# Last two factors of a triangular inverse by doubling: narrower products, in place, with one identity product per head half

## The diff under test

Level 4 changes only columns 16 to 63 of each 64x64 product, level 5 only columns 32 to 63. The two levels now compute, and cast, those columns alone: 48 and 32 of 64. The cast goes back into the buffer that holds the product so far (XQ[0]), where the other columns stay; before, the levels alternated between two buffers. The identity's matmul is now one for each half over all 8 chunks (384 and 256 columns, ahead of the power's matmuls, which add to it), where there were 16 of 64 columns. VectorE waits, before it writes AR of a head, until the "rt" step of two heads earlier has been read out. The order of the steps is the same.

```diff
--- before.py
+++ after.py
@@ -30,6 +30,7 @@
 RINGS = {"z": [0, 1, 3, 4, 2, 5, 6, 7], "m": [4, 3, 2, 5, 6, 1, 0, 7], "p": [6, 5, 2, 4, 3, 1, 0, 7], "c": [7, 0, 1, 2, 3, 4, 5, 6], "mg": [0, 1, 2, 3, 4, 5, 6, 7]}
 NW = 6
 NWO = 11
+FIRST = {0: 0, 4: 16, 5: 32}
 TILES = [8, 0, 1, 2, 3, 4, 5, 6, 7]
 THIRDS = [slice(0, 347), slice(347, 694), slice(694, 2 * PT + NS)]
 
@@ -1128,19 +1129,21 @@
                     if lev == 4:
                         pe.wait_ge(*emptied(("lx", p, hp, 3, 1)))
                 pe.wait_ge(*room(st))
-                xin, y = (MSB if lev == 0 else XQ[lev % 2]), YL[lev % 2]
+                xin, y = (MSB if lev == 0 else XQ[lev % 2 if lev < 4 else 0]), YL[lev % 2]
                 if 1 <= lev <= 3:
                     for ch, r in both(4, g * 4):
                         o = ps(st)[r, :].rearrange("p (w a m) -> p w a m", w=2, m=64)[:, :, ch - g * 4, :]
                         pe.matmul(o, lhsT=y[r, ch, :], rhs=xin[r, :, ch, :], start=True, stop=False)
                         i = pe.matmul(o[:, 1, :], lhsT=ident_b[r, r], rhs=xin[r, 1, ch, :], start=False, stop=True)
                 else:
+                    f = FIRST[lev]
+                    x = ps(st)[:, 0:NCH * (64 - f)].rearrange("p (a m) -> p a m", m=64 - f)
+                    if lev:
+                        for r in ROWS:
+                            pe.matmul(x[r], lhsT=ident_b[r, r], rhs=xin[r, 1, :, f:64], start=True, stop=False)
                     for ch, r in both():
-                        o = ps(st)[r, ch * 64:(ch + 1) * 64]
-                        w = 0 if lev == 0 else 1
-                        i = pe.matmul(o, lhsT=y[r, ch, :], rhs=xin[r, w, ch, :], start=True, stop=not w)
-                        if w:
-                            i = pe.matmul(o, lhsT=ident_b[r, r], rhs=xin[r, 1, ch, :], start=False, stop=True)
+                        i = pe.matmul(x[r, ch, :], lhsT=y[r, ch, :], rhs=xin[r, 1 if lev else 0, ch, f:64], start=not lev,
+                                      stop=not lev or ch == NCH - 1)
                 i.then_inc(fill(st), 1)
             elif k == "ly":
                 hp, lev = st[2:]
@@ -1451,9 +1454,12 @@
                 if 1 <= lev <= 3:
                     act.copy(out=o[:, :, g * 4:(g + 1) * 4, :],
                              in_=ps(st)[:].rearrange("p (w a m) -> p w a m", w=2, m=64)).then_inc(empty(st), 1)
+                elif lev == 0:
+                    act.copy(out=o[:, 0, :, :], in_=ps(st)[:].rearrange("p (a m) -> p a m", m=64)).then_inc(empty(st), 1)
                 else:
-                    act.copy(out=o[:, 0 if lev == 0 else 1, :, :],
-                             in_=ps(st)[:].rearrange("p (a m) -> p a m", m=64)).then_inc(empty(st), 1)
+                    f = FIRST[lev]
+                    act.copy(out=XQ[0][:, 1, :, f:64], in_=ps(st)[:, 0:NCH * (64 - f)].rearrange("p (a m) -> p a m", m=64 - f)).then_inc(
+                        empty(st), 1)
             elif k == "ly":
                 act.wait_ge(*filled(st))
                 act.copy(out=YL[(st[3] + 1) % 2], in_=ps(st)[:].rearrange("p (a m) -> p a m", m=64)).then_inc(empty(st), 1)
@@ -1772,6 +1778,8 @@
                 dve.wait_ge(s("ep"), n + 1)
                 dve.wait_ge(s("bv"), n + 1)
                 dve.wait_ge(s("km"), n + 1)
+                if n >= 2 and FULL[before(p, hp, 2)[0]]:
+                    dve.wait_ge(*emptied(("rt",) + before(p, hp, 2)))
                 dve.tensor_tensor(out=AR[:, :, 0:64], in0=c3(T2), in1=EPt[:, :, 0:64], op=ALU.mult)
                 if full:
                     dve.tensor_tensor(out=AR[:, :, 64:128], in0=c3(Rt), in1=EPt[:, :, 1:65], op=ALU.mult)
```

## What the kernel has to compute

```python
def wkv7_scan(r, decay, k, v, a_vec, b_vec, s0):
    def step(S, inp):
        r_t, d_t, k_t, v_t, a_t, b_t = inp
        sa = jnp.einsum('bhvk,bhk->bhv', S, a_t)
        S = S * d_t[:, :, None, :] + sa[..., None] * b_t[:, :, None, :] + v_t[..., None] * k_t[:, :, None, :]
        y = jnp.einsum('bhvk,bhk->bhv', S, r_t)
        return S, y
```

## The kernel as it stood

| | |
|---|---|
| time, median of 3 executions | 1714.35 us (1709.94 to 1717.55) |
| time of the profiled execution, and its span | 1716.33 us, 1715.3 us |
| spans of the 8 cores | 1702.9 to 1715.3 us |
| TensorE matmuls | 1619.9 us busy, 94%, 23071 of them |
| VectorE | 1105.3 us busy, 64% |
| ScalarE | 1053.2 us busy, 61% |
| chain of waits that ended last | TensorE 79%, issue 7%, ScalarE 7%, VectorE 6%, DMA 1% |
| line 1141, matmuls with the power at levels 0, 4, 5 | 1536, 193 ns each from start to end |
| line 1143, matmuls with the identity at levels 4, 5 | 1024, 193 ns each from start to end |
| line 1455, casts of levels 0, 4, 5 on ScalarE, 128x512 | 96, 585 ns each, 56.2 us |

### Profiler output for the unedited kernel

The page is one execution under the profiler, slowest core; times in us unless marked ns, Lnnn a source line. Parts: engine busy times, 40 slices in busy tenths (PEclk is TensorE's granted clock), DMA queues, the critical chain, the costliest instruction groups (busy, mean ns, idle before and its releaser), DMA issues.

```text
span 1715.3 us, 60494 instructions; the slowest of 8 cores (1702.9 to 1715.3 us)
## 1 busy us (share of the span) xinstructions
PE 1619.9 (94%) x23071; PEld 997.2 (58%) x23071; DVE 1105.3 (64%) x2349; ACT 1053.2 (61%) x1918; POOL 89.5 (5%) x173
## 2 busy tenths in 40 slices
PE   6898899889999999999999999999899999999997
PEld 3454555555556666666666666666566666666443
DVE  4656786677677779898989898988732222222433
ACT  4589789988888777777777777786621111111222
POOL 2000000000000000000000000000011111100000
PEclk9899999999999999999999999999999999999999
DMA  9632221220121232414242424243366655543442
GB/s 251 96 74 77 39 40 39 79 39 15 27 40 27 40 64 46 89 46 90 49 90 50 91 47 95 41 94 64 80 99 102 105 100 100 100 75 53 171 155 101
DMA packets 73921, 132.16 MB, mean 77 GB/s; under 512 B 42917, under 2 KB 43150, under 8 KB 70366
## 3 DMA queue, kind: packets, MB, share of 16 engines
q0 software_dynamic: 24512, 72.91, 25.8%
q1 hardware_dynamic: 49134, 55.39, 10.6%
HBM read 187.59 MB, written 13.67 MB: 117 GB/s over the span
## 4 chain that ended last, share of the span: by engine, by line
PE 79%; issue 7%; ACT 7%; DVE 6%; DMA 1%; DVEq 0%; ACTq 0%; SPq 0%
PE pb L1053 26%; PE pb L1265 12%; PE pb L1275 6%; PE pb L1306 6%; PE pb L977 4%; PE pb L1135 3%; PE pb L1154 2%; PE pb L1115 2%; PE pb L1141 2%; PE pb L1095 1%; PE pb L1173 1%; PE pb L1203 1%; PE pb L1011 1%; DVE s_ARENA L1930 1%; PE pb L997 1%
## 5 line engine op out<-in xcount | busy, mean ns | idle before, releaser
L1053 PE MATMUL pb<-s_hTB,s_WB 128*128 128x264 bf16 (+1 forms) x2304 | 391.6, 312 | 5.0 <-issue 1.8
L1053 PEld LDWEIGHTS pb<-s_hTB,s_WB 128*128 128x128 bf16 x2304 | 202.9, 98 | 109.8 <-issue 22.5
L1581 ACT ACTIVATE s_ARENA<-pb 128x347 f32<-128x347 f32 (+1 forms) x90 | 41.3, 459 | 284.0 <-PE pb L1265 284.0
L1265 PE MATMUL pb<-s_hTB,s_WB 128*128 128x347 bf16 (+1 forms) x1440 | 214.8, 311 | 0.4 <-DVEq L1649 0.4
L1988 DVE TENSOR_TENSOR s_ARENA<-pb,s_ARENA 128x347 f32<-128x347 f32 (+1 forms) x96 | 49.8, 519 | 245.7 <-PE pb L1275 244.7
L1053 PE MATMUL pb<-s_HA,s_WB 128*128 128x512 bf16 x768 | 201.1, 391 | 0.1
L1265 PEld LDWEIGHTS pb<-s_hTB,s_WB 128*128 128x128 bf16 x1440 | 140.7, 98 | 71.5 <-issue 0.9
L1452 ACT CAST s_ARENA<-pb 128x512 bf16<-128x512 f32 x192 | 108.3, 584 | 40.2 <-PE pb L1136 39.2
L774 POOL DMA_DIRECT2D s_WB<-w_in x106 | 56.2, 530 | 1357.1 <-PE pb L1053 1101.2
L1275 PE MATMUL pb<-s_HA,s_ARENA 128*128 128x347 bf16 (+1 forms) x768 | 115.7, 311 | 0.0
L1135 PEld LDWEIGHTS pb<-s_ARENA 64*64 64x64 bf16 x1536 | 74.7, 106 | 66.1 <-issue 64.1
(11 more groups left out here) (271 smaller groups left out, 3247.0 us busy)
## 6 DMA issues: line engine op xcount, KB each, us to landing
s_WB<-w_in POOLq DMA_DIRECT2D x106, 512.0 KB, 5.4
s_ARENA<-rows SPq DMA_DIRECT2D x80, 128.0 KB, 3.8
s_hTB<-xprev SPq DMA_DIRECT2D x8, 1024.0 KB, 12.9
s_ARENA<-xown SPq DMA_DIRECT2D x8, 1024.0 KB, 5.6
s_hTB<-xown SPq DMA_DIRECT2D x8, 1024.0 KB, 6.0
yp<-s_hTB SPq DMA_DIRECT2D x16, 512.0 KB, 2.7
s_ARENA<-wout POOLq DMA_DIRECT2D x11, 512.0 KB, 6.4
s_ARENA<-swkv SPq DMA_DIRECT2D x8, 512.0 KB, 6.1
```

Of the source, the lines that this page charges most:

```text
L1053: i = pe.matmul(ps(key, m)[:, 0:c.stop - c.start], lhsT=wt[:, kc, :], rhs=HT[p // 2][:, kc, first + c.start:first + c.stop], start=(kc == ...
L1265: i = pe.matmul(ps(st, h)[:, 0:c.stop - c.start], lhsT=wt[:, kc, :], rhs=hTB[:, kc, c], start=(kc == 0), stop=(kc == 15))
```

## On the chip

About level: a run takes 0.35% less time than it did.

| | before | changed |
|---|---|---|
| median time | 1714.77 us (15 runs) | 1708.77 us (15 runs) |
| ratio to before, 95% interval | | 0.9965 (0.9955 to 0.9976) |
| profiled execution: time, slowest core's span | 1716.33, 1715.3 us | 1706.59, 1705.5 us |
| TensorE matmuls | 23071 | 22175 |

The medians, here and in the experiments, contain a few disturbed executions (1.76 to 1.91 thousand us here), which the ratio leaves out, so differences are taken from the ratios. The change made the kernel 6.0 us faster (4.1 to 7.7).

A forecast was written before the change was run, and what follows sets the result against it. TensorE was taken to bound the stretch where the chain runs; shorter level 4 and 5 steps save 0.41 us a head, 13 us over 32 heads, about 11 counted, giving 1703 us, range 1694 to 1712.

The forecast's parts named there:

- the direction: Whole kernel: faster, with chances of 0.6 for over 0.5% faster, 0.35 for within 0.5%, 0.05 for slower.
- That TensorE bounds the stretch: Where the chain runs, TensorE sets the time: busy 98 of 100 us at 900 to 1000 us, 88 early on.
- That a small matmul costs the same at 48 or 32 columns: Levels 4 and 5: the power's 16 small matmuls still take 0.28 us, about 17 ns each, when narrowed.
- That the identity's product costs 0.16 and 0.11 us: TensorE, levels 4 and 5: the wide identity matmuls take 0.16 us at 384 columns, 0.11 at 256, halves side by side.
- the forecast's case of the two halves one after the other: Identity's product on TensorE: if its halves ran in sequence, 5 us of saving would be left, 1709 us.
- the 0.3 us feared: Levels 4 and 5: the wide identity product delays the 16 matmuls adding to it in the same bank, 0.3 us a level.
- The step that failed: TensorE, levels 4 and 5: steps go from 0.62 to 0.44 and 0.39 us, saving 13 us over 32 heads.
- That 11 of 13 us reach the end, the rest lost to other engines in the early stretch,: Whole kernel: about 11 of the steps' 13 us count, as part of the early stretch hangs on other engines.
- That the shorter casts help: ScalarE, levels 4 and 5: 585 ns casts lose 0.1 and 0.2 us, some 10 us in all, helping early.
- That the new wait of VectorE costs nothing: VectorE's added wait names work it did itself long before, so it costs nothing.
- The strongest way to a slower end: Freed TensorE time becomes waits for VectorE, 88% busy, and wide identity products delay others: about 1721 us; slower's chance 0.05.

## Review

### Why the direction and the range were right, and the size only in part

**The main cause of the 6 us.** The steps of levels 4 and 5 hold TensorE for less time: with a full matmul behind them from 0.63 us to 0.53 and 0.47 us, with small ones behind them from 0.53 us to 0.41 and 0.38 us (medians), 9.0 us over 32 heads in the mean of the cores. Their 16 per-chunk identity matmuls became two wide ones. With merging and full columns alone the kernel took 1715.8 us (0.9993 of before), with narrow columns and the identity per chunk 1715.4 us (0.9991), with both 1708.8 us (0.9965). Narrowing pays only once the identity's product is a wide matmul, whose time goes by its columns (medians from first start to the next matmul's: 0.22 to 0.24 us at 512 columns for both halves together, 0.16 at 384, 0.13 at 256). Two kernels with their instructions at the same places, one with 64 columns and one with 48 and 32, have 5.7 us between their steps on TensorE and differ by 4.8 us in time (1.7 to 8.6). Of that pair ScalarE's casts differ too, by 9.5 us; narrow casts alone were worth 1.5 us or nothing.

**That TensorE bounds the stretch** was right in that sense, and too simple. It is 98% busy from 900 to 1000 us in the kernel before, but with the identity's matmuls of both levels left out, a further 7.5 us of TensorE, the kernel took 1711.6 us and was no faster. Its stops at block ends were 3.1 us longer than the changed kernel's, and TensorE was at half clock (granted clock 0.50) for 7 us more. TensorE's own idle time was taken as given, and it isn't.

**That a small matmul costs the same at 48 or 32 columns** was right: 16 take 0.25 us at 64, at 48 and at 32 columns, and 32 with 48 columns take the 0.62 us they took with 64. **That the identity's product costs 0.16 and 0.11 us** was right within 0.03 us: in level 4 the identity starts at 700.72 and the rest at 700.88, in level 5 at 704.20 and 704.34. So the forecast's case of the two halves one after the other, which also gives 1709 us, is not what happened, and the wide product does not hold up the matmuls that add to it by the 0.3 us feared either. The Trainium skill, on the page "TensorE: Matmul & The Clock Gate", section "LDWEIGHTS (loading the stationary operand)", says that a weight load's time goes by the columns of the weights and not by its rows. Here the weights had 64 columns throughout, and 16 matmuls took 0.25 us at 64, 48 and 32 moving columns; that fits a pace set by the loads, but no run changed the loads. The page's formula, columns over 1.2 in ns, would be an estimated 53 ns for each of these loads; the traces show a matmul every 16 ns, so in this stream the formula doesn't set the pace, and the measurement decides.

**The step that failed is the size of the saving: 13 us were expected of the steps, 9.0 were measured.** The step before was read from its first start to the first start of the projection's matmul behind it, 0.62 us. That holds the change-over from the last small matmul to the first full one. What should be left of it was read from 16 matmuls with other small ones behind them, 0.28 us, which has no such change-over. Where small ones stand behind it, the old step takes 0.53 us and not 0.62. The kernel before, core 0, at the end of a step whose first start is 711.63:

```profile
712.10 0.19 PE L1141 MATMUL pb<-s_ARENA 64*64 64x64 bf16 x1
712.13 0.19 PE L1143 MATMUL pb<-s_ARENA,s_ident_b 64*64 64x64 bf16 x1
712.25 1.04 PE L1053 MATMUL pb<-s_hTB,s_WB 128*128 128x512 bf16 x4
```

The last small matmul holds TensorE 0.12 us, one among its like 0.02 to 0.03. The change hardly touches that (0.11 to 0.12 us with 32 and 48 columns). From first start to last start the step falls from 0.50 us to 0.41 and 0.355 (medians), which is 0.24 us a head, 7.8 us over the kernel, and not 13; the rest of the 9.0 is not in these medians (the last matmul's slot, steps that stopped midway).

**That 11 of 13 us reach the end, the rest lost to other engines in the early stretch,** was the wrong picture: 6.0 us were measured, 0.35% and not over 0.5%. The early half (head 0 to 17) gained 11.7 us in the traces, more than its steps; the late half (head 17 to 31) lost 3.3. The reason is mostly where the instruction stream stops. TensorE takes its instructions in blocks of 256 (the kernel before has 197 transfers for 50456 instructions, and all 84 stops over 0.2 us that follow no semaphore lie at a block's end on the six cores with complete records); where a block's transfer comes late it stands idle, in the kernel before mostly early (11.2 us, and 1.1 us late). The change removes 1792 TensorE instructions, so that the ends of the blocks fall elsewhere: 5.5 us early and 6.3 us late (6.6 early, with one stop a core that ends at a wait whose semaphore had long been released). The late half's loss is mostly these stops: 5.2 us more of them, against 3.5 us less in its steps; 1.6 us of its 3.3 us remain for other waits and the clock. The kernel with merging alone, which has the change's places and all 64 columns, shows the same shift with nearly the old steps: 7.0 us shorter early, 5.7 us longer late. The changed kernel with 112 more instructions ahead of the chain was 7.7 us faster than before, with 176 more it was 4.8 us slower (about 1719.6 us by the ratio). So the measured 6 us hold the shorter steps and an effect of place of the same order, whose part in the 6 us can't be given to the microsecond: no kernel has the shorter steps and the old places, and the kernel before was timed at one place only. That the time fell into the forecast's range, 1694 to 1712 us, is therefore in part luck: the same change stands outside it with 176 more instructions in front.

**That the shorter casts help** was neither shown nor ruled out. Narrow casts with TensorE's steps as long as before gave 1.5 us less (interval from 4.3 less to 1.0 more). **That the new wait of VectorE costs nothing** was right: its 14 waits take 21 ns each and no idle time lies before them. **The strongest way to a slower end,** freed time turning into waits for VectorE, isn't what took the late half's gain: with 18 us less VectorE work there the changed kernel still lost 1.3 us of its 3.3 us against the kernel before with the same relief, while its stops at block ends were 4.5 us longer. About 2 us of the late loss at most can be VectorE's.

### What to carry to other kernels

When a step of small matmuls is to be shortened, count its matmuls, not their columns, and read the old and the new step with the same kind of neighbour behind it: the last matmul's slot (0.12 us before a full matmul, 0.03 before a small one) made most of the difference between the 13 us forecast for the steps and the 9 measured. Before a difference of half a per cent between two kernels with thousands of TensorE instructions is put down to the edit, move the stream of each by a hundred instructions or so and time them again; here two such places of one kernel were 12.5 us apart, of which 1.6 us are the added instructions themselves.

### What the runs showed of the hardware

- TensorE's instruction stream stops at blocks of 256 instructions, each one transfer of 16384 bytes on the instruction queue that takes 0.9 to 1.4 us in 9 of 10 cases (197 transfers for 50456 instructions before, 190 for 48664 changed). After a stop TensorE goes on 1.3 to 1.5 us after the transfer's end (8 in 10 of 57 stops before). Between the first head and the merge the stops sum to 9.7 to 14.9 us in the mean of a kernel's cores, over the nine kernels, single ones to 3.7 us. The Trainium skill, on the page "Runtime: NRT & Kernel Launch", section "Instruction fetch mechanics", describes refills in 16 KiB blocks of 256 instructions, and the traces agree. It calls the crossing mostly hidden; here most blocks are (57 stops over 0.5 us among 984 block ends from 105 to 1215 us, 6 cores of the kernel before), but the rest is what the kernel's half per cent hangs on, and the measurement decides.
- In or within 5 us after a stop of TensorE over 1.4 us the granted clock went to its lower level, 1.2 GHz (0.50), for 3.4 or 6.8 us, in 20 of 22 cases of the kernel before, 10 of 20 of the changed one, 17 of 21 with the shift by 112 and 19 of 27 with the shift by 176; with stops of 0.6 to 1.0 us in 2 of 32 before and 1 of 25 changed.
- 64x64 matmuls on the two halves run side by side, one starting every 16 ns on average, whatever their columns between 32 and 64.
